# Down product of a feed-forward in three products, its loops written out, split buffers that alternate, root's table loaded early

## The edit

The feed-forward loops are written out over all 22 items on every engine. The product of the gate (`ff`) is itself split: ScalarE rounds it to `ff_hi`, VectorE writes `ff_lo` in its place, and the down weights become a split stage as well. The number of a split item over all stages, modulo 2, gives its buffer, and an item waits for the use of the second one before it, whatever its stage. In the last two items of up the first two items of down are split. Each norm has a one-column activation with Sqrt before its squares. The first item of `sc_in` is split before its norm and the second in it; of `w_in` the second moves into the norm.

```diff
-DENSE = dict(ada=(1, 48), qkv=(1, 6), win_out=(1, 4), up0=(2, 11), down0=(1, 11), sc_in=(1, 12), sc_out=(1, 4),
-             up1=(2, 11), down1=(1, 11), w_in=(1, 11), cmp=(1, 2), w_out=(1, 4), w_ple=(1, 1), gate=(1, 4))
+DENSE = dict(ada=48, qkv=6, win_out=4, up0=22, down0=11, sc_in=12, sc_out=4,
+             up1=22, down1=11, w_in=11, cmp=2, w_out=4, w_ple=1, gate=4)
...
-SPLIT_STAGES = ("qkv", "up0", "sc_in", "up1", "w_in", "w_out", "gate")
+SPLIT_STAGES = ("qkv", "up0", "down0", "sc_in", "up1", "down1", "w_in", "w_out", "gate")
 PLAN, DENSE_ITEMS = plan_weights()
+SPLIT_ITEMS = [(name, k) for name in SPLIT_STAGES for k in range(PLAN[name]["items"])]
...
+        ff_hi = placed("ff_hi", A_at, FC * TT)[:].rearrange("p (c t) -> p c t", c=FC)[:, :, 0:T]
+        ff_lo = placed("ff_lo", A_at, FC * TT)[:].rearrange("p (c t) -> p c t", c=FC)[:, :, T:TT]
...
+        def split_count(name, k):
+
+            return PLAN[name]["split"] + k + 1
+
+        def split_buf(name, k):
+
+            return (PLAN[name]["split"] + k) % 2
+
+        def may_split(e, name, k):
+
+            n = PLAN[name]["split"] + k
+            if n >= 2:
+                e.wait_ge(*used(*SPLIT_ITEMS[n - 2]))
...
@@ GpSimd @@
+            def ffn(L):
                 S = ffs[L]
-                act = ff.rearrange("p (c t) -> p c t", c=FC)
-                with pool.Fori(0, 2) as i:
-                    for j in range(11):
-                        jj = i * 11 + j
-                        b = j % 2
-                        pool.wait_ge(S["silu"], jj + 1)
-                        pool.wait_ge(S["shift"], jj * 4 + 4)
-
-                        pool.tensor_tensor(act[:, bass.ds(jj, 1), 0:Tn].rearrange("p o t -> p (o t)"), ffn_buf(2, b, Tn), ffn_buf(1, b, Tn),
-                                           ALU.mult).then_inc(S["act"], 1)
+                for j in range(FC):
+                    pool.wait_ge(S["silu"], j + 1)
+                    pool.wait_ge(S["shift"], j * 4 + 4)
+
+                    pool.tensor_tensor(ff[:, j, T:TT], ffn_buf(2, j % 2), ffn_buf(1, j % 2), ALU.mult).then_inc(S["act"], 1)
...
@@ ScalarE @@
-            def round_item(name, k, i=0):
-
-                w = has_landed(act, name, k, i)
-                may_split(act, name, k, i)
-                act.activation(wd_hi[:, k % 2], w, ACT.Copy).then_inc(split_hi, 1)
+            def round_item(name, k):
+
+                w = has_landed(act, name, k)
+                may_split(act, name, k)
+                act.activation(wd_hi[:, split_buf(name, k)], w, ACT.Copy).then_inc(split_hi, 1)
...
                 src = hT if src is None else src
+                bring_in(ACT.Sqrt, 0)
...
-            def ffn(L, Tn):
-                S = ffs[L]
+            def ffn(L):
+                S, up, down = ffs[L], f"up{L}", f"down{L}"
+
+                def rounded(j):
+                    act.wait_ge(S["act"], j + 1)
+                    act.activation(ff_hi[:, j], ff[:, j, T:TT], ACT.Copy).then_inc(S["act_hi"], 1)
+
                 bring_in(ACT.Silu, L)
-                with act.Fori(0, 2) as i:
-                    for j in range(11):
-                        jj, b = i * 11 + j, j % 2
-                        for s in range(2):
-                            act.wait_ge(S["up"], jj * 2 + s + 1)
-
-                            act.wait_ge(S["act"], jj - 1 if j else jj)
-                            act.activation(ffn_buf(s, b, Tn), ps[:, 2 * b + s, 0:Tn], ACT.Copy,
-                                           scale=conv(L, 1, s)[:, bass.ds(jj, 1)]).then_inc(S["center"], 1)
-                        act.wait_ge(S["shift"], jj * 4 + 2)
-                        act.activation(ffn_buf(2, b, Tn), ffn_buf(0, b, Tn), ACT.Silu).then_inc(S["silu"], 1)
-                        if j + 2 < 11:
-                            round_item(f"up{L}", j + 2, i)
-                    with act.If(i < 1):
-                        for k in range(2):
-                            round_item(f"up{L}", k, i + 1)
+                for j in range(FC):
+                    b = j % 2
+                    for s in range(2):
+                        act.wait_ge(S["up"], j * 2 + s + 1)
+                        if j >= 2:
+                            act.wait_ge(S["act"], j - 1)
+                        act.activation(ffn_buf(s, b), ps[:, 2 * b + s, 0:T], ACT.Copy, scale=conv(L, 1, s)[:, j:j + 1]).then_inc(S["center"], 1)
+                    act.wait_ge(S["shift"], j * 4 + 2)
+                    act.activation(ffn_buf(2, b), ffn_buf(0, b), ACT.Silu).then_inc(S["silu"], 1)
+                    if j + 2 < FC:
+                        round_item(up, j + 2)
+                    else:
+                        round_item(down, j + 2 - FC)
+                    if j >= 1:
+                        rounded(j - 1)
+                rounded(FC - 1)
+                for k in range(2, 11):
+                    round_item(down, k)
...
             norm(1, before=lambda: first_two("up0"))
-            ffn(0, T)
-            norm(2, before=lambda: first_two("sc_in"))
+            ffn(0)
+            round_item("sc_in", 0)
+            norm(2, before=lambda: round_item("sc_in", 1))
             short_conv()
             norm(3, before=lambda: first_two("up1"))
-            ffn(1, T)
-            for k in range(2):
-                round_item("w_in", k)
-            norm(4)
+            ffn(1)
+            round_item("w_in", 0)
+            norm(4, before=lambda: round_item("w_in", 1))
...
@@ VectorE @@
             def first_two(n, name):
 
-                split_item(name, 0)
+                if n != 2:
+                    split_item(name, 0)
                 modulation(NORM_GROUPS[n])
                 split_item(name, 1)
 
-            def ffn(L, Tn, after=None):
-                S = ffs[L]
-                with dve.Fori(0, 2) as i:
-                    for j in range(11):
-                        jj, b = i * 11 + j, j % 2
-                        for s in range(2):
-                            y = ps[:, 2 * b + s, 0:Tn].rearrange("p (g t) -> p g t", t=T)
-                            c = ffn_buf(s, b, Tn).rearrange("p (g t) -> p g t", t=T)
-                            dve.wait_ge(S["center"], jj * 2 + s + 1)
-
-                            dve.scalar_tensor_tensor(out=c[:, :, 1:T], in0=y[:, :, 0:T - 1],
-                                                     scalar=conv(L, 0, s)[:, bass.ds(jj, 1)], in1=c[:, :, 1:T],
-                                                     op0=ALU.mult, op1=ALU.add).then_inc(S["shift"], 1)
-                            dve.wait_ge(S["shift"], jj * 4 + 2 * s + 1)
-                            dve.scalar_tensor_tensor(out=c[:, :, 0:T - 1], in0=y[:, :, 1:T],
-                                                     scalar=conv(L, 2, s)[:, bass.ds(jj, 1)], in1=c[:, :, 0:T - 1],
-                                                     op0=ALU.mult, op1=ALU.add).then_inc(S["shift"], 1)
-                        if j + 2 < 11:
-                            split_item(f"up{L}", j + 2, i)
-                    with dve.If(i < 1):
-                        for k in range(2):
-                            split_item(f"up{L}", k, i + 1)
-
-                for k in range(2 if after else 0):
-                    split_item(after, k)
+            def ffn(L, after):
+                S, up, down = ffs[L], f"up{L}", f"down{L}"
+
+                def rest(j):
+                    dve.wait_ge(S["act_hi"], j + 1)
+                    dve.tensor_tensor(ff_lo[:, j], ff[:, j, T:TT], ff_hi[:, j].bitcast(F32), ALU.subtract).then_inc(S["act_lo"], 1)
+
+                for j in range(FC):
+                    b = j % 2
+                    for s in range(2):
+                        y, c = ps[:, 2 * b + s, 0:T], ffn_buf(s, b)
+                        dve.wait_ge(S["center"], j * 2 + s + 1)
+
+                        dve.scalar_tensor_tensor(out=c[:, 1:T], in0=y[:, 0:T - 1], scalar=conv(L, 0, s)[:, j:j + 1], in1=c[:, 1:T],
+                                                 op0=ALU.mult, op1=ALU.add).then_inc(S["shift"], 1)
+                        dve.wait_ge(S["shift"], j * 4 + 2 * s + 1)
+                        dve.scalar_tensor_tensor(out=c[:, 0:T - 1], in0=y[:, 1:T], scalar=conv(L, 2, s)[:, j:j + 1], in1=c[:, 0:T - 1],
+                                                 op0=ALU.mult, op1=ALU.add).then_inc(S["shift"], 1)
+                    if j + 2 < FC:
+                        split_item(up, j + 2)
+                    else:
+                        split_item(down, j + 2 - FC)
+                    if j >= 1:
+                        rest(j - 1)
+                rest(FC - 1)
+                for k in range(2, 11):
+                    split_item(down, k)
+
+                split_item(after, 0)
                 dve.wait_ge(mod_ready, modulated(NORM_GROUPS[2 * L + 1]))
-                residual(S["down"], Tn, 48 * L + 40)
+                residual(S["down"], T, 48 * L + 40)
...
@@ TensorE @@
-            def ffn(L, Tn, a_hi, a_lo):
```

(143 more changed lines are left out.)

## What the kernel has to compute

```python
def dwconv3(x, w):
    xp = jnp.pad(x, ((0, 0), (1, 1), (0, 0)))
    return xp[:, :-2] * w[0] + xp[:, 1:-1] * w[1] + xp[:, 2:] * w[2]

def conv_ffn(a, w_up, conv_w, w_down):          # 1024 -> 2 x 2816 -> 1024
    g, u = jnp.split(dwconv3(a @ w_up, conv_w), 2, axis=-1)
    return (jax.nn.silu(g) * u) @ w_down
...
        h = h + g1 * y_lat                       # mixer of layer i
        h = h + g2 * conv_ffn(modulate(rms_norm(h, norm_ffn[i]), sh2, sc2),
                              ffn_w_up[i], ffn_conv[i], ffn_w_down[i])
...
def second_block(x, ...):
    for i in range(DEPTH_2):                     # DEPTH_2 = 1
        u = rmsnorm(h, ln1[i])
        proj = u @ w_in[i]
        ...
        h = h + mix @ w_out[i]
        h = h + moe(rmsnorm(h, ln2[i]), ...)     # 32 experts, 4 per token
        h = h + (p[i] @ w_ple[i]) * jax.nn.sigmoid(rmsnorm(h, ln_ple[i]) @ w_ple_gate[i])
    return rmsnorm(h, ln_f)
```

## Where the time went without the edit

| | |
|---|---|
| Median of 3 runs | 2124.77 us (2121.67 to 2126.93) |
| Profiled execution's own time | 2124.01 us |
| Its span | 2122.2 us |
| Mean granted TensorE clock | 0.951 |
| PE busy | 1938.0 us (91%), 11646 instructions |
| DVE busy | 677.8 us (32%) |
| ACT busy | 532.4 us (25%) |
| POOL busy | 47.8 us (2%) |
| Chain that ended last, by engine | PE 59%; DMA 28%; DVE 6%; ACT 4% |
| Down products, L1706, PE | 154.2 us, 704 records |
| Queue of weights | 589.77 MB |

### One profiled run, no edit

How to read it: one execution, slowest core, us unless ns; L and a number is a source line. 1 busy time by engine, 2 the same in 40 slices (tenths; PEclk the granted TensorE clock), 3 DMA queues, 4 the chain that set the end, 5 groups by cost and what they waited for, 6 DMA issues and landing times.

```text
span 2122.2 us, 30455 instructions
## 1 busy us (share of the span) xinstructions
PE 1938.0 (91%) x11646; PEld 1310.9 (62%) x11646; DVE 677.8 (32%) x1489; ACT 532.4 (25%) x967; POOL 47.8 (2%) x64
## 2 busy tenths in 40 slices
PE   5879999999999999997899999999999999999977
PEld 2744699987979987974744444444443444444436
DVE  3565276305446702446311111111111111111124
ACT  3226354204344502436211111111111111011123
POOL 0100011000001100000000000000000000000000
PEclk8979999999999999988789999999999999999988
DMA  8347554345454433501569999999999999999960
GB/s 349 129 158 284 236 185 180 139 159 210 148 212 169 176 132 149 180 11 33 218 250 422 422 422 422 422 422 422 422 422 422 422 422 422 422 422 422 422 266 20
DMA packets 83781, 592.43 MB, mean 279 GB/s; under 512 B 9120, under 2 KB 11680, under 8 KB 12032
## 3 DMA queue, kind: packets, MB, share of 16 engines
q1 hardware_dynamic: 83424, 589.77, 69.0%
q10 hardware_dynamic: 288, 1.71, 0.2%
HBM read 590.39 MB, written 1.05 MB: 279 GB/s over the span
## 4 chain that ended last, share of the span: by engine, by line
PE 59%; DMA 28%; DVE 6%; ACT 4%; issue 2%; SPq 1%; ACTq 0%; DVEq 0%
DMA ring<-in_experts 26%; PE ps L1908 15%; PE ps L1526 7%; PE ps L1522 7%; PE ps L1706 7%; PE ps L1523 7%; PE ps L1508 3%; PE ps L1896 2%; PE ps L1579 1%; PE ps L1554 1%; DVE wd_lo L968 1%; ACT wd_hi L636 1%; PE ps L1919 1%; DMA ring<-in_weights 1%; DVE A L1031 1%
## 5 line engine op out<-in xcount | busy, mean ns | idle before, releaser
L1908 PE MATMUL ps<-ring,A 128*64 128x512 f32 x3168 | 701.0, 596 | 51.7 <-ACT A L887 31.7
L1908 PEld LDWEIGHTS ps<-ring,A 128*64 128x64 f32 x3168 | 247.9, 137 | 481.0 <-issue 481.0
L1522 PE MATMUL ps<-aL_hi,wd_hi 128*128 128x256 f32 x1152 | 306.3, 301 | 21.8 <-DVE aL_lo L1001 14.3
L1421 DVE TENSOR_TENSOR A<-ps,W 128x512 f32<-128x512 f32 x66 | 45.4, 688 | 794.0 <-PE ps L1934 794.0
L1523 PE MATMUL ps<-aL_lo,wd_hi 128*128 128x256 f32 x1152 | 296.8, 292 | 0.0
L1522 PEld LDWEIGHTS ps<-aL_hi,wd_hi 128*128 128x128 f32 x1152 | 231.2, 201 | 33.7 <-issue 16.3
L1523 PEld LDWEIGHTS ps<-aL_lo,wd_hi 128*128 128x128 f32 x1152 | 232.9, 202 | 0.2
L968 DVE TENSOR_TENSOR wd_lo<-ring,wd_hi 128x2048 fp32r<-128x2048 f32 x81 | 185.5, 2297 | 148.7 <-ACT wd_hi L636 148.7
L636 ACT ACTIVATE wd_hi<-ring 128x2048 fp32r<-128x2048 f32 x81 | 153.6, 1905 | 78.1 <-DMA ring<-in_weights 64.0
L1526 PE MATMUL ps<-aL_hi,wd_lo 128*128 128x256 f32 x1152 | 167.8, 290 | 5.7 <-DVE wd_lo L968 5.7
L879 ACT ACTIVATE A<-ps 128x512 f32<-128x512 f32 x66 | 39.4, 597 | 485.4 <-PE ps L1908 485.4
(11 more groups left out here) (275 smaller groups left out, 1684.5 us busy)
## 6 DMA issues: line engine op xcount, KB each, us to landing
ring<-in_experts SPq DMA_DIRECT2D x396, 1024.0 KB, 19.9
ring<-in_weights SPq DMA_DIRECT2D x162, 1024.0 KB, 4.9
tab<-in_tables ACTq DMA_DIRECT2D x1, 1296.0 KB, 8.7
hT<-in_x SPq DMA_DIRECT2D x1, 1024.0 KB, 9.4
hT<-in_ctx SPq DMA_DIRECT2D x1, 1024.0 KB, 11.6
out<-aT SPq DMA_DIRECT2D x1, 1024.0 KB, 3.9
A<-in_tables SPq DMA_DIRECT2D x1, 548.0 KB, 5.7
small<-in_small ACTq DMA_DIRECT2D x1, 377.0 KB, 3.3
```

The source lines that it names most:

```text
L1421: dve.tensor_tensor(m_gl[:, j].rearrange("p c h n -> p (c h) n"), ps[:, 6 + j, :].rearrange("p (c n) -> p c n", c=8), b_up[:, bass.ds(e * ...
L1522: pe.matmul(out, wd_hi[:, b, c, cols], a_hi[:, c, :], start=(c == 0), stop=False)
L1908: mm = pe.matmul(ps[h * CAP:(h + 1) * CAP, bank, :], x[:, k + c, :], w[:, c, h], start=(first and c == 0), stop=(last and c == 3))
```

## Expected

TensorE, at full granted clock nearly throughout, was taken as the limit where the change acts. Savings of 23.4 us (down, two layers), 9.9 (hand-over), about 4 (table) and about 3.5 (short convolution) made 41 us: 2084 us, range 2074 to 2095.

## On the chip

Run time went down by 1.2%.

| | before | changed |
|---|---|---|
| Median | 2124.39 us (2121.67 to 2126.93, 4 runs) | 2097.95 us (2096.67 to 2099.33, 4 runs) |
| Ratio | | 0.9876, 95% interval 0.9859 to 0.9893 |
| Profiled execution's own time, span | 2124.01 us, 2122.2 us | 2099.33 us, 2097.6 us |
| Mean granted clock | 0.951 | 0.953 |
| PE, DVE, ACT busy | 1938.0, 677.8, 532.4 us | 1912.3, 738.9, 589.4 us |

So 26.4 us less; the forecast was 41 us less, 2084 us, with 2074 to 2095 as its range.

The account below looks back on a forecast made before the run.

Parts of the forecast that it names:

- the hand-over in the middle of up: Feed-forward up loops: written out with alternating buffers, the slow chain steps vanish, saving 5.6 us and, in layer 1, about 4.3 us.
- the added rounding and subtracting stays off the path: Feed-forward weight items: ScalarE needs 1.9 us and VectorE 2.3 us of TensorE's 5.76 us, so no time is added.
- both layers end alike: End of down: the same product saving and residual cost counted for both feed-forward layers, 23.4 us for the two.
- a table loaded ahead saves time: Norms: the root's 1.28 us table load outlasts the last sum of squares by about 0.5 us; seven loads, about 4 us saved.
- The product itself: Down product: a layer's 176 full products fall from 76.3 to 63.4 us in three products, 12.9 us less.
- bare residual steps: Behind down: the eight sums end within 2 us, leaving part of the 3.44 us of residual steps bare; about 1.2 us back.
- Before the short convolution: Ahead of the short convolution: one rounding (about 1.6 us) and one subtraction (1.9 us counted) leave the path, about 3.5 us saved.

## Review

### Why the prediction was wrong

The direction was right and so was the main mechanism, but the gain was put too high: 2084 us was said with a range of 2074 to 2095, and it took 2097.95 us, 2096.19 us when run again. The main cause of the gain is the down product in three fp32r products. With it alone put back in whole fp32 the kernel took 2123.44 us, and nearly the whole gain was gone; 7.8 us of that is a wait behind the product of layer 0 that grows with it (17.0 us from the last product to the root of the next norm in place of 9.2), the rest the product: 10.2 us in layer 1 (222.9 against 212.7 us) and 11.3 us in layer 0. The second cause, by the traces, is that the hand-over in the middle of up is gone, 5.6 and 4.3 us. Three steps failed: that the added rounding and subtracting stays off the path, that both layers end alike, and that a table loaded ahead saves time.

**The product itself, said to be 12.9 us per layer less 1.2 us for bare residual steps: right where it is fed in time.** In the changed kernel the stage of layer 0 went from 76.3 to 65.1 us (402.24 to 467.35 us), not to 63.4: all items but the first run at 5.76 us, and the first took 7.5 us at a granted clock of 0.79, behind a wait of 2.7 us. With the ff_lo subtractions moved into the down stage, the stage of layer 1 took 63.6 us, and that layer was 12.8 us shorter than with the fp32 product. The 1.2 us for bare residual steps were not seen: from the first sum behind the product to the root it was 5.39 us before and 4.86 us in layer 1 of the changed kernel (801.07 to 805.93 us), less by just the 0.5 us of the table. The Trainium skill, FP8 and Floating Point Precision, section TensorE Precision Notes, says that true FP32 takes four passes through the array. The trace comes near it: 0.433 us for an fp32 product and 0.12 us for one of fp32r at the same size is a ratio of 3.6. So three fp32r products are cheaper than one fp32 product.

**That the added rounding and subtracting stays off the path: wrong, and this step cost about 5 us.** I compared each engine's work per item with TensorE's 5.76 us and found room. What counts is the round through the engines: rounding 1.91 us, subtraction 2.29, ff_lo 0.33, two taps 0.9, Silu 0.4, then the next rounding, as each engine takes them in program order. The 0.33 us of ff_lo brought this round to 5.84 us. TensorE still kept its 2.88 us a tile through all of up, but the other two fell behind item by item, and in front of down it waited 2.7 us in place of 1.6 and ran the first item at the lower clock. With the ff_lo subtractions moved into the down stage the kernel took 2090.53 us, 5.7 us less than the changed kernel run again; the two layers were 3.0 and 2.8 us shorter, 1.1 us of each from the wait and 1.5 us from the first item.

**Layer 0 and layer 1 taken as alike: wrong, by 4.5 us.** I took no account of where the next stage's first item stands in the program. Its rounding and subtraction now precede the residual and the squares on ScalarE and VectorE, and in layer 0 its transfer waits for the cell of the last down item. It landed 465.35 us into the run, the residual began at 469.51 us, and TensorE, idle 3.1 us, came back at a granted clock of 0.74; the way from the last down product to the root took 9.2 us. With the item in a cell that was free early it took 4.7 us and the whole 2090.61 us. This edit and the one for ff_lo were tried alone, not together; what they give together is open.

**The hand-over in the middle of up, between the two passes of the hardware loop, said to be 9.9 us: right.** Before, one tile there took 7.15 us in layer 1 in place of 2.88, and in layer 0 two tiles took 7.51 and 3.88 us; now all tiles there take 2.88 us, so 5.6 and 4.3 us are gone. Layer 1 without the three-product form was 6.6 us shorter than before (229.5 to 222.9 us): 4.3 us are the hand-over, 0.5 us the table, and 1.7 us come from the start of down, which before ran its first 8 us at a granted clock of 0.79 and without that form at 1.00.

**The root's table ahead, said to save 4 us: wrong, it saved nothing.** I took the 0.5 us by which the load outlasts the last sum, times seven, and did not ask what ScalarE waits for in front of the squares. In the three norms behind a residual it waits, the early load is hidden, and 0.5 us each is saved. Behind attention and behind the experts ScalarE has just been busy, and the load of 1.28 us, with its activation of 0.2 us, stands bare: 0.5 us are lost in the first case and 0.6 to 1.8 us in the second. By the traces the whole lies between 0.3 us saved and 0.9 us lost; without the early load the kernel took 2093.59 us, 2.6 us less than the changed kernel run again, and the rest of that is not explained. The Trainium skill, ScalarE: Activation LUTs, section What ACT_TABLE_LOAD costs, gives 1283 ns for the load and about as much again for a drain. The load is as long here; the drain is not seen, as in the kernel before the root begins at 2067.58 us behind a load of 1.28 us that began at 2066.29 us.

**Before the short convolution, said to be 3.5 us: half.** The stretch is 1.7 to 2.1 us shorter. The rounding that left the path gave 0.5 us and not 1.6: from the root to ScalarE's copy of the modulation product it was 4.07 us before and is 3.60 us now. One rounding less uncovered that product itself, 3.62 us of TensorE behind the sums (470.20 to 473.84 us with the item in a cell that was free early); before, it lay behind the two roundings.

The sum, by the profiles before and after: the feed-forward layers 12.3 and 16.7 us less, the short convolution 2.1 less, the experts and the gate 2.3 more, and 4.2 more in the first stretch, which a repeat of the same kernel did not have. That is 24.6 us, the difference of the spans. Layer 1 met its forecast (4.3 + 12.9 - 1.2 + 0.5 = 16.5 us; 16.6 us in the repeat) by luck: the longer wait and the lower clock at the start of down were made up for by the 1.2 us that were not given back and by the lower clock that the kernel before had there. Layer 0, where 17.8 us were forecast, gave 11.7 us in the repeat.

### What to carry to other kernels

Check work that is added beside a bottleneck engine by the round through all engines in program order, not only by each engine's share: here 0.33 us an item on an engine that was a third busy let the round fall behind, and the bottleneck engine paid at the end of the stage, with a wait and the lower clock behind it. The chain of a profile can lie on the engines that are behind while the bottleneck engine still keeps its own pace; its own rows tell. Work that is put ahead on an in-order engine brings its own waits along: ask for each such item whether its transfer has landed and what stands behind it. A table loaded ahead pays only where the engine is sure to wait just after; where it has come straight from other work, most of the load hides behind the sum that comes later.

### What was not expected of the hardware

- The early loads and the start differed by 5.8 us between executions of kernels that do almost the same there (254.2 to 260.0 us to the second root), while the long stretch over the experts differed by 2.2 us in 1030. Single profiles are compared by stretches.
- A wait of 1.6 us in front of down left TensorE at its full clock; one of 2.7 us came with 0.79 over the next 8 us, in both layers, and down's first item took 1.5 us longer. The length of the wait alone doesn't decide it: in the kernel before, the same wait of 1.92 us was followed by 1.00 in layer 0 and by 0.79 in layer 1.

```profile
403.10:411.10 8.00, 7.92 (x37) 6.99 (x38) 0.03 (x1) 0.00 (x0) 0.73 (x1) 1.00 0.01 2
749.70:757.70 8.00, 8.00 (x29) 6.77 (x30) 0.00 (x0) 0.00 (x0) 0.73 (x1) 0.79 0.00 0
```

- Loads that are issued in order let one late cell hold back an item whose own cell is free: with the fp32 product the early cell moved the transfer only from 472.88 us to 467.52 us, 69.7 us behind the start of down instead of 76.3.
